# A fused two-block transformer kernel: the second block's weights, from latents to attention output, multiplied in fp32 instead of as split fp32r pairs

## What was changed

All mid chunks are multiplied as fp32, by fp32 operands, one matmul in the place of three. No mid chunk is split any more, nor are the window of the hidden state, the normalised latents, the normalised q latents, the p input and the mixer's input. Each mid chunk has a place and a semaphore of its own, and most land earlier. One chunk that was split by ring (`gate0`) becomes a mid chunk. The convolution's twelve GpSimd taps go to VectorE, and the fifth FFN chunk may land before the mixer's output is done, once the second attention's last values are multiplied. All calls of `mid_hi`, `high_window`, `mid_lo`, `low_window` and `low_pair` are taken out. The products kva and kr, the first block and the FFN stay split as they were.

```diff
-    w("w_in_2", (0, D), cols(1184, 1440))
     w("w_in_2", (0, D), cols(576, 672))
-    for c in (672, 1440, 928, 0):
+    for c in (1184, 672, 1440, 928, 0):
         mid("w_in_2", (0, D), cols(c, c + 256))
...
-        hwh, hwl = at_tile(38.5, 8, C, Ar), at_tile(42, 8, C, Ar)
-        kvh, kvl = at_tile(21, 2, T, Ar), at_tile(36, 2, T, Ar)
-        pacc, ptmp = wpt[:, 1:3, 0:NQ], wpt[:, 3, 0:NQ]
-        qnh, qnl = at_tile(41, 3, C, Ar), at_tile(42, 3, C, Ar)
+        qn = at_tile(41, 3, C)
-        mxh, mxl = at_tile(0, 8, C, Ar), at_tile(1.5, 8, C, Ar)
+        mxa, mxc = at_tile(0, 4, C), at_tile(0.75, 4, C + H)
...
-        def mid_places():
-            return [(a_pair(0), a_pair(4)[1]), (a_pair(8), a_pair(12)[1]), (r1, h2_), (r0, h1),
-                    (a_pair(8, 2), a_pair(10, 2)[1]), (r1, h2_),
-                    (a_pair(0, 2.25), a_pair(2.25, 2.25)[1]), (r2, h0), (b_pair(1, 0), b_pair(1, 1)[1]),
-                    (r0, h1), ((M[:, 0:2048], Mr[:, 0:2048]), a_pair(26)[1]), (r2, h0), (r1, h2_)]
+        mid_places = [a_place(4), a_place(0), a_place(8), a_place(12), r2, h0, a_place(26), a_place(0),
+                      a_place(2.25), h1, r0, r1, h2_, M[:, 0:2048]]
...
@@ SyncE
                 if kind == "w" and wnum[ci] == W_TWO - 2:
-                    mid_land(0, 2)
+                    sp.wait_ge(s_pv, 8)
+                    mid_land("gate0", "val0")
+                if kind == "w" and wnum[ci] == W_TWO - 1:
+                    mid_land("gate1", "val1")
...
-            mid_land(2, 6)
+            used(sp, W_TWO - 1)
+            mid_land("qa0", "qa1", "kvb")
             tail_land(0)
-            mid_land(6, len(mids))
-            for i in (1, 2, 3):
-                tail_land(i)
-            sp.wait_ge(s_pv2, 8)
+            full(sp, "val0")
+            mid_land("qb0", "qb1")
+            full(sp, "kva1")
+            mid_land("e", "mix0")
+            full(sp, "kr")
+            mid_land("mix1", "mix2")
+            tail_land(1)
+            tail_land(2)
+            sp.wait_ge(s_kr, 1)
+            mid_land("mix3")
+            tail_land(3)
+            tail_land(4)
...
@@ GpSimd
-            g.wait_ge(s_cpad, 2)
-            for j in range(2):
-                for t in range(POOL_TAPS):
...
-            for m in MID_POOL:
...
-                g.tensor_tensor(lom[:, 0:words], rawm[:, 0:words], him[:, 0:words].bitcast(F32),
-                                ALU.subtract).then_inc(s_midlop, 1)
...
@@ ScalarE
-            def mid_hi(n=1):
-                for _ in range(n):
...
-                    f(him[:, 0:words], rawm[:, 0:words], ACT.Copy).then_inc(s_midhi, 1)
...
-                f(mxh[:, pair, :], ps[:, OBANK[pair % 2], 0:C], ACT.Copy).then_inc(s_mh2, 1)
+                f(mxa[:, pair, :], ps[:, OBANK[pair % 2], 0:C], ACT.Copy).then_inc(s_mx, 1)
...
@@ TensorE
             def by_token(dst, stat, wts, ks, start, stop):
                 for n, k in enumerate(ks):
-                    (xh, xl), (wh, wl) = stat[k], wts[k]
-                    mm(dst, xh, wh, start=start and n == 0, stop=False)
-                    mm(dst, xh, wl, start=False, stop=False)
-                    ins = mm(dst, xl, wh, start=False, stop=stop and n == len(ks) - 1)
+                    ins = mm(dst, stat[k], wts[k], start=start and n == 0, stop=stop and n == len(ks) - 1)
                 return ins
...
             def nope_keys(i):
-                fill(f"kn{i}", product(ps[:, KNBANK[i], :], wts, kvn))
+                for k in range(2):
+                    ins = mm(ps[:, KNBANK[i], :], kvb[k][:, P * i:P * i + P], kva[:, k, :], start=k == 0, stop=k == 1)
+                fill(f"kn{i}", ins)
...
@@ VectorE
-            taps = [(j, t) for t in range(POOL_TAPS, CW) for j in (0, 1)]
-            late = [(j, t) for t in range(CW) for j in (2, 3)]
-            taps += late[0:8] + [(0, None), (1, None)] + late[8:]
+            taps = [(j, t) for js in ((0, 1), (2, 3)) for t in range(CW) for j in js]
```

More of the change, by code:

```diff
@@ L172, in build @@
         wlo, _ = place("wlo", [P, RAWS, 2048], F32R, raw_at)
-        whi, _ = place("whi", [P, HIS, 2048], F32R)
+        whi, whi_at = place("whi", [P, HIS, 2048], F32R)
+        wf, _ = place("wf", [P, HIS, 2048], F32, whi_at)
         Rpad, r_at = place("R", [P, KD, H + T])
@@ L328, in rst, with a_place @@
             return tok[0:C, 1 + i:2 + i]
[L331 to L335, removed]
         Br = [x[:, :, :].rearrange("p k t -> p (k t)") for x in (Bh, Bl)]
[L337 to L345, removed]
-        def mid_places():
-            return [(a_pair(0), a_pair(4)[1]), (a_pair(8), a_pair(12)[1]), (r1, h2_), (r0, h1),
-                    (a_pair(8, 2), a_pair(10, 2)[1]), (r1, h2_),
-                    (a_pair(0, 2.25), a_pair(2.25, 2.25)[1]), (r2, h0), (b_pair(1, 0), b_pair(1, 1)[1]),
-                    (r0, h1), ((M[:, 0:2048], Mr[:, 0:2048]), a_pair(26)[1]), (r2, h0), (r1, h2_)]
-        tail_raw = [Rf[:, :], Bhf[:, :], Blf[:, :], A[:, 6 * T:14 * T], rawt[:, :], A[:, 22 * T:30 * T]]
-        tail_lo = [Rr[:, :], Br[0], Br[1], Ar[:, 6 * T:14 * T], lot[:, :], Ar[:, 22 * T:30 * T]]
+        r0, r1, r2 = (raw[:, i, :] for i in range(3))
+        h0, h1, h2_ = (wf[:, i, :] for i in range(3))
+        def a_place(tile):
+            return A[:, int(tile * T):int(tile * T) + 2048]
+        mid_places = [a_place(4), a_place(0), a_place(8), a_place(12), r2, h0, a_place(26), a_place(0),
+                      a_place(2.25), h1, r0, r1, h2_, M[:, 0:2048]]
+        tail_raw = [Rf[:, :], Bhf[:, :], Blf[:, :], A[:, 6 * T:14 * T], A[:, 22 * T:30 * T], rawt[:, :]]
+        tail_lo = [Rr[:, :], Br[0], Br[1], Ar[:, 6 * T:14 * T], Ar[:, 22 * T:30 * T], lot[:, :]]
         tail_hi = [Ar[:, 36 * T:44 * T], hit[:, 0, :], hit[:, 1, :]]
@@ L422, in build @@
         FILLS += [f"down{d}" for d in range(ND)] + ["h3T0", "h3T1", "plg0", "plg1", "plg2"]
[L424 to L428, removed]
+        MIDS = ["gate0", "val0", "gate1", "val1", "qa0", "qa1", "kvb", "qb0", "qb1", "e", "mix0", "mix1", "mix2", "mix3"]
+        W_TWO = len(wchunk) - 2
         KNBANK, V2BANK, QBBANK = (1, 2, 6, 1), (3, 0, 2, 6), (4, 7)
         PTBANK, OBANK, GUTBANK = (7, 0), (1, 2), (6, 7)
[L433 to L438, removed]
+        TAIL_RAW_FREE = [None, "kr", "kr", None, None, "mix3"]
+        TAIL_HI_FREE = [None, "qa1", "mix3"]
         POOL_LO = 14
         PLG = ((slice(0, 512), 6), (slice(512, 768), 7), (slice(768, D), 0))
-        MID_POOL = [m for m in range(len(MIDS)) if m not in MID_DVE]
         landed = [16 * (ci // RAWS + 1) for ci in range(len(chunks))]
@@ L515, in build @@
         s_gu, s_z, s_gl, s_fd, s_fh = (sem("s_gu"), sem("s_z"), sem("s_gl"), sem("s_fd"), sem("s_fh"))
-        s_fl, s_plo, s_psum, s_en, s_pTh = (sem("s_fl"), sem("s_plo"), sem("s_psum"), sem("s_en"), sem("s_pTh"))
-        s_pTl, s_h3, s_h3h, s_h3l, s_sgo = (sem("s_pTl"), sem("s_h3"), sem("s_h3h"), sem("s_h3l"), sem("s_sgo"))
+        s_fl, s_plo, s_psum, s_en = sem("s_fl"), sem("s_plo"), sem("s_psum"), sem("s_en")
+        s_h3, s_h3h, s_h3l, s_sgo = sem("s_h3"), sem("s_h3h"), sem("s_h3l"), sem("s_sgo")
         s_ot = sem("s_ot")
         s_traw = [sem(f"s_traw{i}") for i in range(TRAWS)]
-        s_midraw = [sem(f"s_midraw{i}") for i in range(MIDLANDS)]
+        s_mid = [sem(f"s_mid_{name}") for name in MIDS]
         def full(eng, name):
@@ L581, in _, with mid_land @@
                     sp.dma_start(con[:, 0:C_TRI], a["con"][:, 0:C_TRI]).then_inc(s_con, 16)
[L583 to L588, removed]
+            def mid_land(*names):
+                for name in names:
+                    m = MIDS.index(name)
                     src, k, n = mids[m]
-                    sp.dma_start(mid_places()[m][0][0][:, 0:k * n], src).then_inc(s_midraw[m % MIDLANDS], 16)
+                    sp.dma_start(mid_places[m][:, 0:k * n], src).then_inc(s_mid[m], 16)
             for ci, (kind, src, k, n) in enumerate(chunks):
@@ L611, in _ @@
                 if kind == "w" and wnum[ci] == W_TWO - 2:
-                    mid_land(0, 2)
+                    sp.wait_ge(s_pv, 8)
+                    mid_land("gate0", "val0")
+                if kind == "w" and wnum[ci] == W_TWO - 1:
+                    mid_land("gate1", "val1")
             def tail_land(i):
-                if i == 3:
+                if i == 0:
+                    sp.wait_ge(s_wsel, 8)
+                    sp.wait_ge(s_hl, 16)
+                    sp.wait_ge(s_sq, 16)
+                elif i == 3:
                     sp.wait_ge(s_qk2, 8)
+                elif i == 4:
+                    sp.wait_ge(s_pv2, 8)
+                    sp.wait_ge(s_ss, 5)
                 elif i < TRAWS:
@@ L628, in tail_land @@
                 sp.dma_start(dst, src).then_inc(s_traw[i % TRAWS], 16)
-            mid_land(2, 6)
+            used(sp, W_TWO - 1)
+            mid_land("qa0", "qa1", "kvb")
             tail_land(0)
-            mid_land(6, len(mids))
-            for i in (1, 2, 3):
-                tail_land(i)
```

(149 more changed lines are left out.)

75 lines of the change are left out of this document (15 added, 60 removed).

## The computation

```python
def hybrid_mixer(xn, cos, sin, w_in, g_q_a, w_q_b, g_kv_a, w_kv_b,
                 conv_w, conv_b, conv_ln_g, conv_ln_b, w_o):
    proj = xn @ w_in                     # 384 + 256 + 32 + 1024 columns
    q_a, kv_a, k_rope, conv_in = jnp.split(proj, [o1, o2, o3], axis=-1)
    q = (rms_norm_2(q_a, g_q_a) @ w_q_b).reshape(b, s, 8, 96)
    kv = (rms_norm_2(kv_a, g_kv_a) @ w_kv_b).reshape(b, s, 8, 128)
    ...                                  # rope on 32 of the 96 columns
    attn = causal_mla_attention(q_nope, q_rope, k_nope, k_rope, v)
    a, gate = jnp.split(conv_in, 2, axis=-1)
    c = a * jax.nn.sigmoid(gate)
    c = causal_depthwise_conv(c, conv_w, conv_b)      # 31 taps, 512 channels
    c = jax.nn.silu(layer_norm(c, conv_ln_g, conv_ln_b))
    return jnp.concatenate([attn, c], axis=-1) @ w_o

# second_block: h += norm(mix); h += norm(conv_gated_ffn(norm(h)))
#               h += sigmoid(h @ w_ple_gate) * norm(p @ w_ple_proj)
```

## Where the time went without the edit

| | |
|---|---|
| time, median of 3 runs | 576.73 us (576.59 to 578.92) |
| profiled execution | 580.91 us |
| span of its slowest core (core 5) | 579.1 us |
| TensorE busy in the span | 504.6 us (87%) |
| VectorE busy | 448.9 us (78%) |
| ScalarE busy | 293.3 us (51%) |
| GpSimd busy | 159.7 us (28%) |
| chain that ended last | PE 62%, DVE 25%, DMA 6%, ACT 3%, issue 3% |
| mean HBM rate over the span | 152 GB/s |

### Its profile

The page is one execution under the profiler, slowest core; times in us unless marked ns, Lnnn a source line. Parts: engine busy times, 40 slices in busy tenths (PEclk is TensorE's granted clock), DMA queues, the critical chain, the costliest instruction groups (busy, mean ns, idle before and its releaser), DMA issues.

```text
span 579.1 us, 6924 instructions; the slowest of 8 cores (573.7 to 579.1 us)
## 1 busy us (share of the span) xinstructions
PE 504.6 (87%) x2443; PEld 399.2 (69%) x2443; DVE 448.9 (78%) x886; ACT 293.3 (51%) x468; POOL 159.7 (28%) x135
## 2 busy tenths in 40 slices
PE   3627998999989996999999999759579999999876
PEld 3625666888868874656788998445368788887635
DVE  0797698699759977996488678998956877669876
ACT  2236255642332328885265455366546655468453
POOL 0090000000000444589960048364700000000161
PEclk9999999997999997799999999797869999999897
DMA  8979471222111222000612129719442999999500
GB/s 236 320 218 264 144 230 57 74 72 74 72 74 72 93 91 74 0 2 0 218 72 74 43 72 283 277 34 322 180 147 75 283 345 343 340 342 297 165 0 19
DMA packets 13619, 88.31 MB, mean 152 GB/s; under 512 B 1472, under 2 KB 2256, under 8 KB 4752
## 3 DMA queue, kind: packets, MB, share of 16 engines
q1 hardware_dynamic: 13024, 86.12, 45.2%
q0 software_dynamic: 560, 1.74, 1.1%
HBM read 87.59 MB, written 0.26 MB: 152 GB/s over the span
## 4 chain that ended last, share of the span: by engine, by line
PE 62%; DVE 25%; DMA 6%; ACT 3%; issue 3%; SPq 1%; DVEq 0%; ACTq 0%
PE ps L1284 10%; PE ps L1286 10%; PE ps L1285 10%; PE ps L1832 6%; DMA raw<-in_stream_dram 6%; DVE A L2329 3%; PE ps L1799 3%; PE ps L1800 3%; PE ps L1488 3%; DVE A L1952 3%; PE ps L1480 2%; DVE A L2433 1%; PE ps L1553 1%; PE ps L1554 1%; PE ps L1555 1%
## 5 line engine op out<-in xcount | busy, mean ns | idle before, releaser
L1284 PE MATMUL ps<-Bh,whi 128*128 128x512 f32 (+2 forms) x208 | 87.0, 418 | 0.0
L1285 PE MATMUL ps<-Bl,whi 128*128 128x512 f32 (+2 forms) x208 | 84.4, 406 | 0.0
L1286 PE MATMUL ps<-Bh,wlo 128*128 128x512 f32 (+2 forms) x208 | 84.3, 405 | 0.0
L814 ACT ACTIVATE whi<-raw 128x2048 fp32r<-128x2048 f32 (+2 forms) x19 | 34.1, 1795 | 55.7 <-DMA raw<-in_stream_dram 55.7
L1284 PEld LDWEIGHTS ps<-Bh,whi 128*128 128x128 f32 (+2 forms) x208 | 40.7, 196 | 9.7 <-issue 1.5
L1286 PEld LDWEIGHTS ps<-Bh,wlo 128*128 128x128 f32 (+2 forms) x208 | 40.6, 195 | 9.8 <-issue 0.6
L1285 PEld LDWEIGHTS ps<-Bl,whi 128*128 128x128 f32 (+2 forms) x208 | 40.5, 195 | 9.4 <-issue 1.4
L671 POOL COPY A<-A 128x1 f32<-128x1 f32 x4 | 2.8, 694 | 150.5 <-ACT A L934 133.3
L1900 DVE TENSOR_TENSOR wlo<-raw,whi 128x2048 fp32r<-128x2048 f32 (+2 forms) x18 | 38.3, 2127 | 2.5 <-ACT whi L814 2.5
L784 POOL TENSOR_TENSOR Ar<-A,hit 128x2048 fp32r<-128x2048 f32 (+1 forms) x2 | 7.9, 3965 | 99.2 <-ACT hit L1032 99.2
L2329 DVE SCALAR_TENSOR_TENSOR A<-A,vec 128x66 f32<-128x66 f32 x108 | 34.5, 384 | 0.0
(11 more groups left out here) (397 smaller groups left out, 1384.1 us busy)
## 6 DMA issues: line engine op xcount, KB each, us to landing
raw<-in_stream_dram SPq DMA_DIRECT2D x31, 1024.0 KB, 6.9
A<-in_stream_dram SPq DMA_DIRECT2D x6, 2048.0 KB, 13.5
Rf<-in_stream_dram SPq DMA_DIRECT2D x4, 2048.0 KB, 14.5
Bhf<-in_stream_dram SPq DMA_DIRECT2D x3, 2048.0 KB, 16.5
Blf<-in_stream_dram SPq DMA_DIRECT2D x3, 2048.0 KB, 13.6
A<-in_gate_dram SPq DMA_DIRECT2D x4, 1024.0 KB, 11.9
rawt<-in_stream_dram SPq DMA_DIRECT2D x2, 2048.0 KB, 12.2
R<-in_xT_dram SPq DMA_DIRECT2D x4, 512.0 KB, 8.3
```

Source lines behind the costliest of these rows:

```text
L814: f(whi[:, w % HIS, 0:k * nn], raw[:, ci % RAWS, 0:k * nn], ACT.Copy).then_inc(s_hi, 1)
L1284: mm(dst, wh, xh, start=start, stop=False)
L1285: mm(dst, wh, xl, start=False, stop=False)
L1286: return mm(dst, wl, xh, start=False, stop=stop)
```

## Timing with the edit

New time over old: 0.962, so faster.

The changed kernel takes 556.75 us (median of 4 runs, 554.34 to 565.96) where the kernel before took 577.7 (median of 4) beside it: a ratio of 0.962, with an interval of 0.957 to 0.967. Timed again it took 556.12 us, ratio 0.972 (0.960 to 0.984). It is faster, by about 21 us (16 us by the second ratio), where 38 were forecast.

The account below looks back on a forecast made before the run. From about 330 to 445 us the kernel was taken to wait first for TensorE, then mostly for VectorE, slowed by GpSimd's subtractions. Savings net of added taps summed to 42 us, less 4 for new waits: 539 us, range 529 to 552.

Parts of the forecast that it names:

- 13 us were counted on in the attention: Attention, 397 to 421 us: VectorE's instructions stretched beside GpSimd's weight-chunk subtractions return to normal length, saving about 13 us.
- the other terms there: Attention: ScalarE's splits and the p products save 4 us; twelve more convolution taps on VectorE cost 2.5 us.
- the price of an fp32 matmul: TensorE, 256 columns: one fp32 matmul of 0.22 us would replace three parts of 0.12 to 0.13 us.
- the first three gate and value products of the window: Gate and value products before kva1 on TensorE: the cheaper fp32 matmul saves 3.5 us.
- the mixer's output: Mixer's output on TensorE: fp32 saves 4 us, from 11.7 to about 7.5 us.
- 14 us of VectorE's excess: Chain from 355 to 386 us: VectorE's instructions no longer stretched by GpSimd's subtractions, saving about 14 us.
- 4 us of a landing and its split: Before the convolution: the landing of 7.09 us, its split and VectorE's subtraction no longer hold it up, saving 4 us.
- The 4 us that were taken off for new waits: Allowance of 4 us for waits where TensorE now falls due (kr, q products) and for its lower clock.
- the strongest way to slower: TensorE stays at 1.2 GHz, its fp32 products become the chain, FFN prefetch comes late: near 582 us; slower given 0.04.
- their own terms: Savings by stretch: 23.5 us from window to first score, 14.5 in the attention, 4 in the mixer's output, 0 behind it.

## Review

### Why the prediction was wrong: right in where the gain comes from, wrong in what fp32 costs TensorE

The prediction said 539 us, 529 to 552; the kernel takes 556.75 us (577.7 before, ratio 0.962).

**The main cause of the gain.** GpSimd stops subtracting weight chunks, and VectorE, whose instructions had been held through those subtractions (a normalisation of 0.48 us for 3.96), no longer waits. With GpSimd's nine subtractions alone taken out of the kernel before, and every matmul, landing and ScalarE split left in place, the kernel took 553.6 us: ratio 0.956 (0.949 to 0.963), as much as the whole change. With four such subtractions put back into the changed kernel, for nothing, it took 567.1 us in place of 556.1, and the attention (from the first score to the last values) 37.8 us in place of 25.0; four normalisations, held until a subtraction ended, made up those 12.8 us. This part of the forecast held, in kind and in size: 13 us were counted on in the attention from the excess of VectorE's instructions over their usual length, 14.5 with the other terms there, and 15.9 came.

**The step that failed: the price of an fp32 matmul.** The prediction read a row of 3.45 us for sixteen instructions of the FFN's fp32 product as sixteen matmuls of 0.22 us, and set that against a split product's three fp32r parts of 0.12 us, 0.36 together. The code issues eight matmuls there, for eight blocks of 128 rows: the trace has two instructions for each fp32 matmul, and 256 columns cost 0.43 us. So fp32 is dearer than the split by a fifth, not cheaper by two fifths. Two terms of the sum change sign by this: the first three gate and value products of the window (the core's 96 tokens; 256 columns each) were to save 3.5 us, and by their rows cost about 1.8 more (10.4 us for 48 instructions, where 72 fp32r parts take 8.5 to 8.6); the mixer's output was to save 4 and costs 2.3 more (32 matmuls at 0.43 make 13.8 of the measured 14.0 us of that stretch; it had been 11.7). The Trainium skill bears on it, in the page FP8 and Floating Point Precision, section TensorE Precision Notes: true fp32 takes four passes through the array. By that, 256 columns would cost four times one fp32r part, 0.47 to 0.48 us as an estimate; the rows have 0.43.

**What hung on it: the hold of the chain.** The sum took 14 us of VectorE's excess in the stretch from the turning of the window to the first score, and 4 us of a landing and its split, wholly off the chain. VectorE did lose it: the 32x512 product went from 5.01 to 0.68 us. But that stretch fell by 8.6 us only, from 62.8 to 54.2, because TensorE was busy through all but 0.5 us of 55 there: with keys, values and q products at the higher price it became the chain, and VectorE idled for it. The 4 us that were taken off for new waits were far too few. That the price is the missing part is shown by leaving out half of each fp32 sum, which puts a product at about the price that was reckoned with: that stretch fell to 43.0 us and the mixer's output to 7.8, and the kernel took 543.9 us. (q's sums were cut to two thirds, since they have three blocks.) Nor did the split products let this stretch go further: with them kept and GpSimd's subtractions alone taken out it fell by 7.3 us, to 55.5, for there TensorE and a landing of 13 to 19 us were the chain. That landing was 576 KB of q weights, asked for right behind 2 MB of the FFN. Time that one engine loses is saved only down to the next engine's work; the sum didn't look at that.

**A second thing that was not seen: a small landing behind a large one.** The change moved the landing of the fifth FFN chunk, 2 MB, ahead of the 384 KB row g_mix_post_2 (the gain of the norm behind the mixer), which VectorE needs right after the mixer's output. It came 12.8 us after it was asked for. At fp32's price the mixer's output on TensorE hides most of that: with the row asked for first and nothing else changed, it gave back 1.3 us of the stretch behind it. With the half sums it was hidden no longer, and cost 5.5 us there (12.9 against 7.4). With the half sums and the row first, the kernel took 539.1 us beside 556.1 of the changed kernel on the same chip: the sum of the forecast comes out when its wrong price is made true and this landing is out of the way. That it does so to 0.1 us is chance: the stretches came out up to 4 us from their own terms (43.1 us against 39.3 forecast in the first), and the 4 us taken off for waits that had no place of their own made up for it.

**The clock, and the strongest way to slower.** The prediction's slower case had the fp32 products become the chain with TensorE left at 1.2 GHz. The first half of it came, the second didn't: TensorE's granted clock was 1.00 (the 2.4 GHz level) on every core from the window to the end of the mixer's output, and on the slowest core TensorE was busy for 91.6 of these 94 us. In the attention of the kernel before it was 0.64 to 0.75, with TensorE busy for 31 to 34 us of 41, as it stood waiting for VectorE. With half of each fp32 sum left out TensorE had more idle time, and the clock was 0.91 to 0.96 up to the first score and 0.86 to 1.00 in the attention. How much of the attention's 15.9 us came from the higher clock was not separated.

**What stays open.** The kernel with GpSimd's subtractions alone taken out took 553.6 us, on another chip than the 556.1 us of the changed kernel, and that is no proof that it is faster; the stretches say 97.9 against 100.7 us. That kernel leaves nine low parts out; one that keeps them and has them made by VectorE or ScalarE was not tried, so how much of the gain is to be had with the split products kept whole is unknown. It also lets TensorE go on without waiting for the low parts, and only in the attention was VectorE's hold tested by itself; up to the first score the two are not separated. The first block ended 3 to 4 us earlier in all the later traces, also where nothing ahead of it was changed. In that stretch the granted clock was 0.94 to 0.96 in the trace of the kernel before and 0.97 to 0.98 in that of the changed one, with TensorE busy for about as long, so the clock of the one execution is the likely cause, but it is not shown; the same may have lengthened the stretches behind it.

### What to carry to other kernels

Before one counts rows of a trace as operations, one counts the calls in the code: an fp32 matmul is two instructions here, and 0.43 us for 256 columns against 0.36 for a three-part fp32r product, so fp32 buys freedom for the other engines with TensorE's time. Bulk work on GpSimd is not free help to a VectorE on the chain: each 128x2048 subtraction held one of its instructions for 2 to 4 us. And a change that takes work off one engine should be summed once more on the engine that becomes the chain, and its small late landings put ahead of its large ones.

### What the runs showed of the hardware that I had not expected

That GpSimd stops VectorE was expected; how wholly, was not. A VectorE normalisation begun 0.04 us before the GpSimd subtraction (389.24 and 389.28) still waited to its end, 3.92 us for 0.48. What was stopped had its operands in SBUF (in the traces' names, TENSOR_SCALAR 96x512, SCALAR_TENSOR_TENSOR 128x66, TENSOR_TENSOR 32x512). In the kernel before, a product of a PSUM tile with an SBUF one went through in the midst of a subtraction, and the SBUF-only product behind it did not. From VectorE's timeline of the kernel before, 360 to 365 us, with GpSimd's row for that time:

```profile
361.38 0.69 DVE L2370 TENSOR_TENSOR A<-ps,M 32x512 f32<-32x512 f32 x1
362.10 3.08 DVE L2373 TENSOR_TENSOR Ar<-A,Ar 128x512 fp32r<-128x512 f32 x1
```

```profile
360.10 4.54 POOL L778 TENSOR_TENSOR wlo<-raw,whi 128x2048 fp32r<-128x2048 f32 x1 [0.94 <-ACT whi L825]
```

The Trainium skill says the same in the page SBUF — State Buffer, section SBUF: two separate sides: the two engines share one pair of ports, under "an exclusive lock, not a bandwidth split", which a VectorE instruction needs when it has two SBUF inputs, against a GpSimd instruction that reads SBUF, or when it runs in a two-port mode. With that rule the traces agree: the instruction with one SBUF input beside a PSUM one went through, and the one with two was held until about GpSimd's end (365.18 and 364.64 us). The normalisation has one SBUF tensor and a scalar for each row, and was held too, which would make it one of a two-port mode; its 0.48 us for 512 columns, against 0.68 for a product of 512, fits that, but no run here shows the mode. The page adds that whichever starts first gets the ports; the recorded starts of 389.24 and 389.28 have VectorE ahead, and it was VectorE that waited, so starts so close don't tell who gets them.
